# Sparse attention: compressed product ahead of a low part, second unit's product ahead of third's maxima, two chunks of the first output tile among the last units

### Which function is being tuned?

```python
def nsa_mixer(h, w_in, cmp_pos, cmp_w1, cmp_w2, w_o):
    proj = (h @ w_in).astype(F32)
    q, kc, vc, ks, vs, kw, vw, gates = jnp.split(proj, splits, axis=-1)
    ...
    sc = jnp.where(vis, jnp.einsum('bgrqd,bgnd->bgrqn', qb, k_cmp), NEG)
    p_cmp = jax.nn.softmax(sc, axis=-1) * jnp.any(vis, axis=-1)[:, None]
    o_cmp = jnp.einsum('bgrqn,bgnd->bgrqd', p_cmp, v_cmp)
    ...
    o_slc = jnp.einsum('bgrqk,bgqkd->bgrqd', jax.nn.softmax(sc, axis=-1), vsel)
    ...
    o_win = jnp.einsum('bgrqk,bgkd->bgrqd', jax.nn.softmax(sc, axis=-1), vwin)
    return gb[..., 0:1] * o_cmp + gb[..., 1:2] * o_slc + gb[..., 2:3] * o_win
    ...
    return o.astype(h.dtype) @ w_o
```

### What was edited?

On VectorE, the split of the tile behind `kw` (`next_split`) moves from ahead of the compressed probabilities' sum, reciprocal and products to behind them; and `probability(1)` moves from behind `maximum(2)` to ahead of it. On TensorE, chunks 2 and 6 of the first output tile are multiplied ahead of the transposes of unit 14 (there are units 0 to 15), and its other six chunks at the place where all eight were.

```diff
--- before.py
+++ after.py
@@ -621,10 +621,10 @@
                         mid2()
                 last.then_inc(tile_used, 1)
 
-            def accumulate(n, slot, hi, lo, start, stop):
+            def accumulate(n, slot, hi, lo, start, stop, chunks=range(KC), done=True):
 
                 pe.wait_ge(lo_ready, n + 1)
-                for d in range(KC):
+                for d in chunks:
                     if stop and d >= 4:
                         pe.wait_ge(x_ready, KC * (at.norm - 2) + d - 3)
                     for k in range(2):
@@ -634,7 +634,8 @@
                                    start and d < 4 and k == 0, stop and k == 1)
                     if stop and d < KC - 1:
                         last.then_inc(chunk_done, 1)
-                last.then_inc(tile_used, 1)
+                if done:
+                    last.then_inc(tile_used, 1)
 
             def ffn():
                 n0, f0 = at.tile, at.ffn
@@ -1329,14 +1330,20 @@
                 for i in range(1, n + 2):
                     if i + 1 < n:
                         logits(i + 1)
+                    if i == n - 1:
+                        pe.wait_ge(n_exp, n - 1)
+                        pe.wait_ge(n_olo, 2)
+                        accumulate(at.tile, at.tile % SPL, mT_hi[:, 0:2, :], mT_lo[:, 0:2, :], True, False, (2, 6), False)
                     if i <= n:
                         turn_probs(i - 1)
                     if i >= 2:
                         weigh(i - 2)
                 at.norm += 1
-                for j in range(4):
+                accumulate(at.tile, at.tile % SPL, mT_hi[:, 0:2, :], mT_lo[:, 0:2, :], True, False, (0, 1, 3, 4, 5, 7))
+                at.tile += 1
+                for j in range(1, 4):
                     pe.wait_ge(n_olo, 2 * j + 2)
-                    next_accumulate(mT_hi, mT_lo, 2 * j, j == 0, j == 3)
+                    next_accumulate(mT_hi, mT_lo, 2 * j, False, j == 3)
 
             pe.wait_ge(prep, 2)
             for i in range(24):
@@ -2635,7 +2642,7 @@
                 at.mem += 1
                 at.head += X_HEADS
 
-            def duplicate(dst, shift):
+            def duplicate(dst, shift, split_next=True):
 
                 dve.wait_ge(tile_used, at.tile + 1)
                 b = at.proj % 4
@@ -2649,7 +2656,8 @@
                                              r[:, :, shift:S].broadcast_to([64, 2, S - shift]), ALU.mult)
                 last.then_inc(bank_free[b], 1)
                 at.proj += 1
-                next_split()
+                if split_next:
+                    next_split()
 
             def nsa():
                 q, kk = area(A_Q, KC, S), area(A_KK, NSA_KV, 2, S)
@@ -2711,13 +2719,14 @@
                                         vis.unsqueeze(2).broadcast_to([P, TT, NSA_HEADS, 16]), ALU.add))
                 chain(dve.tensor_reduce(cmp_max, rows16, AX_X, ALU.max))
                 dve.tensor_tensor(rows16, rows16, heads(cmp_max, 32, 16), ALU.subtract).then_inc(cmp_shifted, 1)
-                duplicate(kk[:, :, 1, :], 0)
+                duplicate(kk[:, :, 1, :], 0, split_next=False)
                 dve.wait_ge(cmp_exp, 1)
                 chain(dve.tensor_reduce(cmp_sum, rows16, AX_X, ALU.add))
                 chain(dve.reciprocal(cmp_sum, cmp_sum))
                 both = cmp_sum.rearrange("p (a b) -> p a b", a=2)
                 chain(dve.tensor_tensor(both, both, gt[:, :, 0:48:3], ALU.mult))
                 dve.tensor_tensor(rows16, rows16, heads(cmp_sum, 32, 16), ALU.mult).then_inc(cmp_prob, 1)
+                next_split()
                 s, wT = area(A_S3, 2, 4, S), area(A_WT3, 4, 512)
                 units = [(c, t) for c in range(KC) for t in range(TT)]
                 n = len(units)
@@ -2744,10 +2753,11 @@
                 maximum(1)
                 evacuated()
                 probability(0)
+                probability(1)
                 for i in range(2, n + 3):
                     if i < n:
                         maximum(i)
-                    if 2 <= i <= n:
+                    if 3 <= i <= n:
                         probability(i - 1)
                     if 2 <= i <= n + 1:
                         j = i - 2
```

### Where does the old version spend its time?

The page is one execution under the profiler, slowest core; times in us unless marked ns, Lnnn a source line. Parts: engine busy times, 40 slices in busy tenths (PEclk is TensorE's granted clock), DMA queues, the critical chain, the costliest instruction groups (busy, mean ns, idle before and its releaser), DMA issues.

```text
span 1881.2 us, 32496 instructions
## 1 busy us (share of the span) xinstructions
PE 1866.1 (99%) x13266; PEld 1723.0 (92%) x13266; DVE 1286.3 (68%) x1452; ACT 973.8 (52%) x1331; POOL 138.7 (7%) x164
## 2 busy tenths in 40 slices
PE   9999999999999999999999999999999999999998
PEld 7999999899999999999999999999999969999997
DVE  6676787776466666766895766676669686566665
ACT  6454565565354446444554544454445575345444
POOL 1020100131010003000120100010001001010000
PEclk9999999999999999999999999999999999999999
DMA  7554453434445544655353455545554505435553
GB/s 293 215 187 179 158 180 145 146 135 175 150 146 187 194 178 158 222 181 195 141 212 122 179 182 186 190 180 180 182 194 168 199 1 192 164 117 201 193 185 113
DMA packets 45701, 324.80 MB, mean 173 GB/s; under 512 B 5293, under 2 KB 5429, under 8 KB 6560
## 3 DMA queue, kind: packets, MB, share of 16 engines
q1 hardware_dynamic: 44208, 316.56, 46.5%
q0 software_dynamic: 1248, 6.77, 1.1%
q10 hardware_dynamic: 144, 0.00, 0.0%
HBM read 322.26 MB, written 1.06 MB: 172 GB/s over the span
## 4 chain that ended last, share of the span: by engine, by line
PE 92%; DVE 6%; ACT 1%; issue 1%; POOL 0%; POOLq 0%; DVEq 0%; ACTq 0%
PE PS L679 25%; PE PS L547 15%; PE PS L548 15%; PE PS L549 15%; PE PS L682 13%; DVE w_lo L2043 2%; DVE xT L2066 1%; PE PS L759 1%; PE PS L777 1%; PE PS L1278 1%; DVE x L2124 1%; PE PS L1317 1%; PE PS L1297 0%; PE PS L1343 0%; ACT w_hi L1368 0%
## 5 line engine op out<-in xcount | busy, mean ns | idle before, releaser
L2043 DVE TENSOR_TENSOR w_lo<-raw,w_hi 128x2048 fp32r<-128x2048 f32 x296 | 682.1, 2307 | 224.4 <-ACT w_hi L1368 224.0
L679 PE MATMUL PS<-xT,w_hi 128*128 128x512 f32 x2096 | 744.9, 399 | 0.5 <-DVE w_lo L2043 0.2
L1368 ACT ACTIVATE w_hi<-raw 128x2048 fp32r<-128x2048 f32 x297 | 567.4, 1911 | 283.2 <-PE PS L549 277.2
L682 PE MATMUL PS<-xT,w_lo 128*128 128x256 f32 x2096 | 588.4, 281 | 0.0
L679 PEld LDWEIGHTS PS<-xT,w_hi 128*128 128x128 f32 x2096 | 394.0, 188 | 95.5 <-DVE w_lo L2043 1.0
L682 PEld LDWEIGHTS PS<-xT,w_lo 128*128 128x128 f32 x2096 | 396.0, 189 | 0.2
L547 PE MATMUL PS<-h_hi,w_hi 128*128 128x256 f32 x1280 | 364.3, 285 | 0.1
L548 PE MATMUL PS<-h_lo,w_hi 128*128 128x256 f32 x1280 | 362.1, 283 | 0.0
L549 PE MATMUL PS<-h_hi,w_lo 128*128 128x256 f32 x1280 | 362.0, 283 | 0.0
L547 PEld LDWEIGHTS PS<-h_hi,w_hi 128*128 128x128 f32 x1280 | 245.1, 191 | 4.6 <-DVE h_lo L2212 1.0
L548 PEld LDWEIGHTS PS<-h_lo,w_hi 128*128 128x128 f32 x1280 | 245.2, 192 | 0.2
(11 more groups left out here) (333 smaller groups left out, 2514.5 us busy)
## 6 DMA issues: line engine op xcount, KB each, us to landing
raw<-weights SPq DMA_DIRECT2D x299, 1024.0 KB, 4.8
arena<-mems POOLq DMA_DIRECT2D x5, 1024.0 KB, 6.4
x<-x_in SPq DMA_DIRECT2D x1, 1024.0 KB, 7.0
out<-x SPq DMA_DIRECT2D x4, 256.0 KB, 2.9
both<-toep POOLq DMA_DIRECT2D x1, 512.0 KB, 4.0
arena<-toep POOLq DMA_DIRECT2D x1, 512.0 KB, 4.7
con<-consts SPq DMA_DIRECT2D x1, 498.0 KB, 13.1
arena<-dtw SPq DMA_DIRECT2D x1, 256.0 KB, 13.2
```

What stands on the lines that cost most here:

```text
L679: pe.matmul(PS[:, bank + part, :], w_hi[:, slot, w:w + P], xT[:, k].rearrange("p a b -> p (a b)"), start=k == 0, stop=False, skip_group_ch ...
L682: last = pe.matmul(PS[:, bank + part, 0:S], w_lo[:, slot, w:w + P], xT_hi[:, k, :], start=False, stop=k == KC - 1, skip_group_check=True)
L1368: act.activation(w_hi[:, slot, :], raw[:, raw_slot, :], ACT.Copy).then_inc(hi_ready, 1)
L2043: dve.tensor_tensor(w_lo[:, slot, :], raw[:, raw_slot, :], w_hi[:, slot, :], ALU.subtract).then_inc(lo_ready, 1)
```

### How long did it take before?

| what | value |
|---|---|
| time, median of 3 runs (lowest to highest) | 1882.97 us (1882.87 to 1883.14) |
| the profiled execution's own time | 1883.04 us |
| its span | 1881.2 us |
| TensorE matmul busy | 1866.1 us (99%) |
| TensorE weight load busy | 1723.0 us (92%) |
| VectorE busy | 1286.3 us (68%) |
| ScalarE busy | 973.8 us (52%) |
| chain that ended last | PE 92%, DVE 6%, ACT 1%, issue 1% |

### What was expected?

TensorE was taken to bound the kernel (99% busy, 92% of the chain that ended last). Gains of 1.0, 0.5 and 0.8 us summed to 2.3 us: 1882.97 - 2.3 = 1880.7 us, between 1879.8 and 1882.1.

### Did it help?

New time over old: 0.9983, so close to no change.

The change took 1879.61 us (median of 20 runs, 1879.21 to 1880.15) beside 1882.78 us for the kernel before (20 runs, 1882.30 to 1883.28): 3.17 us less, a ratio of 0.9983 with a 95% interval of 0.9977 to 0.9990. That is inside the band of 0.2% that counts as the same here, but the runs of the two kernels do not overlap.

What follows compares the result with a forecast made beforehand.

Steps and rivals of the forecast that it cites:

- the low part: VectorE's 2.29 us split before the compressed probabilities' chain; moved behind it, TensorE's 1.04 us idle shrinks, 1.0 us won.
- the second unit's product: VectorE's product for unit 1's transposes, which wait 0.51 us; made earlier, during the last projection, 0.5 us won.
- the two chunks: Last units: 12 matmuls, 1.44 us, fill 0.97 us idle and push the rest back some 0.5; 0.8 us won.
- The rival: Chunks delay unit 14's transposes and last copies, low part delays first maxima: gains lost, 1883.5 us; slower had chance 0.03.
- The bound: Only TensorE's idle time in the sparse attention can be won; over 0.2% faster needs 3.8 us, more than there is.
- the two terms: Forecast gains of 0.5 us from the second unit's product and 0.8 us from two chunks in the last units.

### Why the gain was right in kind and too small in size

The main cause of the measured 3.17 us is that TensorE's three waits in the sparse attention were taken away or filled: 1.02 us ahead of the transposes of the compressed probabilities, 0.73 us ahead of the second unit's transposes, and 1.29 us in the last units, together 3.04 us. The forecast added up only 2.3 us, because it sized the second and the third of these waits by the idle time that the matmul rows of the trace show. The trace lists matmuls and weight loads in rows of their own, each with its idle time, and the two differ. In the trace the stretch from the matmuls that make the compressed keys to the next stage became 3.04 us shorter (126.36 to 123.32 us). Putting the parts in one after another shows the same in time: 1882.93 us before, 1881.90 with the low part moved alone, 1881.17 with the second unit's product moved too, 1880.49 with one chunk of the output tile among the last units, and, in runs of their own beside a before of 1882.78, 1879.61 with two.

Point by point:

- That TensorE bounds the kernel here, and that a gain in the attention is carried to the end, held. With the low part moved alone, TensorE's later waits stood unchanged in length, and the 1.03 us by which that stretch of the trace shrank came out as 1.03 us of time.
- That moving the low part behind the compressed probabilities' sum and products wins 1.0 us held: 1.02 us. The sum started at 1491.09 us, forecast was 1491.15. This term was sized by how much earlier VectorE can start, which is the whole gain as long as TensorE still waits for it. It does: of the 1.25 us that the weight loads waited, 0.23 us are left. That the 1.04 us of the matmul row came to the same was luck.
- That the second unit's product wins 0.5 us did not hold: it won 0.73 us by the starts in the trace, and 0.72 us when it was added to the kernel with the low part moved. The mechanism was right, the term mis-sized: it took the 0.51 us that the matmul row shows idle, where the row of the weight loads shows a wait of 0.79 us.
- That the two chunks win 0.8 us did not hold: they won 1.29 us. The forecast gave the hole in the last units 0.97 us by matmul idle time, so that 1.44 us of work would push the rest back by 0.5 us, with a little lost on entering the tile twice. This term, too, was mis-sized: the hole held 1.38 us, and the rest was pushed back by 0.15 us, which holds the cost of entering the tile early (the two chunks took 1.53 us). Kernels with one, two and four chunks bear it out: the stretch of the last units took 4.55 us with none and with one, 4.70 with two, 6.13 with four, and four chunks were no faster than two (1879.87 us against a before of 1882.93, 3.06 us less).
- The rival, by which the chunks hold up the last copies and the later low part delays the first maxima, cost nothing to speak of. The low part did hold up the first maxima: their logits were done at 1494.79 us by the trace, VectorE with the low part only at 1495.32, and they started at 1495.36. That is still earlier than before (1495.91), and the second maxima (1496.21) already waited for TensorE again. The two chunks put the last units back by 0.15 us.
- The bound failed by the same step. That only TensorE's idle time can be won would allow 1.04 + 0.51 + 0.97 = 2.52 us by the matmul rows, and 3.04 were won. The low end of the range, 1879.8 us, lay 0.65 us below that bound with no reason stated; that it came so near the result was luck. The time lies 1.09 us below the forecast: the two terms make 0.23 and 0.49 of it, 0.19 lies in the kernel before, whose median of 20 runs was 1882.78 in place of the 1882.97 forecast from, and the rest, some 0.2, is rounding and the 0.13 us that the trace does not show; the 20 runs of a kernel spread over about 0.9 us.

Why the matmul rows are too small can be read, in part, from how they overlap. A 128x128 matmul is recorded as about 0.27 us, yet eight unhindered ones take 1.04 us, so they start about 0.11 us apart. When the next has to wait, the row counts the wait from the recorded end of the last, which lies about 0.16 us behind the moment at which the next could have started. By starts, a wait of 0.51 us in the row lost 0.73 us, and three short ones of 0.24, 0.16 and 0.56 us lost 1.38. With 0.16 us for each wait the rows would give 0.67 and 1.44, so this is an explanation to within some 0.06 us that no run tests by itself. The Trainium skill, in "TensorE: Matmul & The Clock Gate", Part 2: What happens when you issue a matmul, Step-by-step: what each phase is for, says that the drain of one matmul overlaps the fill of the next, and that one alone cannot hide its drain. By that a matmul that has to wait loses more than the gap between the records, and the trace agrees: 0.73 us lost where the records show a gap of 0.51. In the weight-load rows the count runs the other way: unhindered, a load starts 0.11 us ahead of its matmul (1504.43 and 1504.54 us after); after a wait both are recorded at the same moment (1544.16 us before), so each wait there is about 0.1 us too long: 0.79 for a loss of 0.73, 1.68 in three waits for 1.38, and 1.25 less the 0.23 that are left for 1.02. The Trainium skill, in "Perfetto Trace Analysis", Identifying the Most-Contended Engine, says that the busy share of the matmuls is no good measure of how close TensorE is to its limit, as pipelined instructions look smaller in the trace, and asks for the arithmetic rate and the busy share of the weight loads in its place. This trace agrees on the matmuls: in the last units before the change their row was busy for 5.13 of 6.10 us and lacked 0.97, while the hole held 1.38 us. The weight loads' share does not give the size either: they were busy for 3.80 us there and lacked 2.30, and for 5.18 of 6.20 once the hole was filled.

### What carries over to other kernels?

Price a hole in TensorE's work from start to start: compare the stretch with an undelayed repeat of the same instructions, or take the wait of the weight loads less some 0.1 us for each wait; the idle time in the matmul rows was too small for both holes that were emptied or filled here (0.51 for 0.73, 0.96 in three waits for 1.38). Filler work of TensorE won its full time until the hole was full, and nothing after that, so a run with half and one with twice the filler shows the size of a hole. Here, where TensorE bounds and the other engines keep ahead, the gains of three separate holes added up.

### What did the hardware show besides?

The profiled spans differ by 3.6 us, not 3.04, and 0.5 of it does not come from the change. The two matmuls that make the last normalization's row come after 1.49 us in which TensorE stands idle, in both kernels. The timeline of before, and its busy time in a stretch, with the clock behind POOL's column:

```profile
1874.06 1.22 PE L594 MATMUL PS<-both,con 128*128 128x256 f32 x2 [1.49 <-DVE both L2143]
```

```profile
1874.00:1876.00 2.00, 1.22 (x2) 0.50 (x2) 0.69 (x3) 0.92 (x3) 0.00 (x0) 0.50 0.00 0
```

The same two views of after:

```profile
1870.95 0.70 PE L594 MATMUL PS<-both,con 128*128 128x256 f32 x2 [1.49 <-DVE both L2150]
```

```profile
1870.80:1872.80 2.00, 0.70 (x2) 0.30 (x2) 1.21 (x3) 1.01 (x3) 0.00 (x0) 1.00 0.00 0
```

In the execution of before the granted clock had fallen to 0.50 (1.2 GHz) by then, and the pair took 1.22 us; in that of after it was still 1.00 (2.4 GHz), and it took 0.70. The same instructions behind the same idle time ran at either level, and not by kernel: the profiled execution with four chunks also had 1.22 us, those with the low part moved alone, with both VectorE parts and with one chunk 0.70. The times of whole runs go with their granted clock: of the 31 runs of the kernel before beside the experiments, the 11 with a mean granted clock of 0.999 had a median of 1882.64 us, the 20 with 0.998 one of 1883.12. So half a microsecond at the end of a single profile is no evidence for a change; the sum above was taken from starts inside the attention.
